# Toeplitz blocks of a depthwise convolution copied channel by channel before they are loaded as weights

**Profiler page.** One profiled execution on the slowest core, in us unless ns is written; L12 is line 12 of the kernel. 1 busy time (PEld: TensorE's weight loads), 2 busy tenths in 40 slices (PEclk: granted clock), 3 DMA queues, 4 the chain that ended last, 5 costly groups with the idle time before them and its releaser, 6 DMA issues.

```text
span 4193.6 us, 65087 instructions; the slowest of 8 cores (4173.0 to 4193.6 us)
## 1 busy us (share of the span) xinstructions
PE 4083.6 (97%) x22538; PEld 2246.1 (54%) x22538; DVE 2073.9 (49%) x3834; ACT 1478.3 (35%) x2369; POOL 775.3 (18%) x888
## 2 busy tenths in 40 slices
PE   6999999999979999999999999999999999999999
PEld 3444456666634444444444555555566665555555
DVE  2222245555554645455544555555555555555554
ACT  3444422222234444443433333333333333333333
POOL 1111122232333434343433000000000000000000
PEclk9999999999989999999999999999999999999999
DMA  8668566757496767777663811111101111111110
GB/s 189 161 164 172 143 162 187 206 179 217 153 249 145 192 153 191 156 185 154 179 164 112 237 51 51 51 52 41 40 28 46 52 51 51 51 51 51 51 37 30
DMA packets 488656, 507.14 MB, mean 121 GB/s; under 512 B 387154, under 2 KB 408658, under 8 KB 475824
## 3 DMA queue, kind: packets, MB, share of 16 engines
q1 hardware_dynamic: 438720, 331.71, 30.8%
q0 software_dynamic: 49616, 171.27, 14.8%
HBM read 336.25 MB, written 196.67 MB: 127 GB/s over the span
## 4 chain that ended last, share of the span: by engine, by line
PE 94%; DMA 2%; SPq 1%; DVE 1%; issue 1%; ACT 1%; POOL 0%; ACTq 0%; DVEq 0%; POOLq 0%
PE pb L273 65%; PE pb L455 14%; PE pb L274 9%; PE pb L350 4%; PE pb L287 1%; DMA toe<-wpt 0%; SPq L1057 0%; PE pb L338 0%; DMA VT<-norm_g 0%; ACT nT L486 0%; DMA cr<-crs 0%; SPq L1130 0%; DMA n2s<-n2r 0%; ACT sig L504 0%; DVE hgr L659 0%
## 5 line engine op out<-in xcount | busy, mean ns | idle before, releaser
L818 DVE SCALAR_TENSOR_TENSOR cc<-pb,FT,cc 128x257 f32<-128x257 f32 (+1 forms) x1408 | 583.6, 477 | 408.8 <-ACT cc L590 407.5
L273 PE MATMUL pb<-n2w,wgt 128*128 128x257 bf16 x4928 | 641.4, 274 | 2.6 <-DVE actf L840 2.6
L455 PE MATMUL pb<-wdn,actf 128*128 128x512 bf16 x2816 | 610.4, 379 | 0.0
L273 PE MATMUL pb<-n2w,wvl 128*128 128x512 bf16 x2464 | 593.9, 381 | 3.2 <-DVE cc L818 3.2
L273 PEld LDWEIGHTS pb<-n2w,wgt 128*128 128x128 bf16 x4928 | 482.8, 98 | 139.5 <-issue 3.4
L455 PEld LDWEIGHTS pb<-wdn,actf 128*128 128x128 bf16 x2816 | 275.7, 98 | 332.1
L885 POOL TENSOR_TENSOR rstd<-ms,mhalf 128x1 f32<-128x1 f32 (+1 forms) x144 | 88.4, 614 | 1739.9 <-DVE ms L878 1315.9
L588 ACT ACTIVATE cc<-pb,FT 128x256 f32<-128x256 f32 x352 | 198.4, 564 | 512.3 <-PE pb L274 512.3
L273 PEld LDWEIGHTS pb<-n2w,wvl 128*128 128x128 bf16 x2464 | 241.6, 98 | 223.3 <-issue 5.8
L873 DVE TENSOR_TENSOR hr<-pb,hr 128x512 f32<-128x512 f32 x128 | 88.5, 692 | 420.3 <-PE pb L455 420.3
L992 POOL TENSOR_TENSOR merged<-gA,gB 128x512 bf16<-128x512 f32 x128 | 203.3, 1588 | 389.3 <-DVE gB L777 389.1
(11 more groups left out here) (133 smaller groups left out, 5549.5 us busy)
## 6 DMA issues: line engine op xcount, KB each, us to landing
crs<-cout SPq DMA_DIRECT2D x16, 2064.0 KB, 14.2
nT<-nts SPq DMA_DIRECT2D x32, 1024.0 KB, 10.2
xr<-x SPq DMA_DIRECT2D x64, 512.0 KB, 6.5
hs<-xr POOLq DMA_DIRECT2D x64, 512.0 KB, 5.4
hr<-hs SPq DMA_DIRECT2D x64, 512.0 KB, 3.5
out<-hr POOLq DMA_DIRECT2D x64, 512.0 KB, 3.0
xb<-x SPq DMA_DIRECT2D x15, 2048.0 KB, 16.7
toe<-wpt SPq DMA_DIRECT2D x32, 768.0 KB, 7.4
```

The costliest lines, as they stand in the source:

```text
L273: pe.matmul(ps, lhsT=lhsT(kb), rhs=rhs(kb), start=(kb == 0), stop=False)
L455: ins = pe.matmul(pb[:], lhsT=actf[:, (NFB * t + fb) % NA, j * 128:(j + 1) * 128], rhs=wdn[fb // 8][:, fb % 8, half * T:(half + 1) * T], s ...
L818: dve.scalar_tensor_tensor(out=c[:, a:b], in0=ps[:, lo:lo + b - a], scalar=w, in1=c[:, a:b], op0=ALU.mult, op1=ALU.add).then_inc(*V.step(key))
```

**Old kernel.**

- median of 3 executions: 4193.69 us (4193.2 to 4376.81)
- profiled execution, its own time: 4194.68 us
- its span, slowest core: 4193.6 us
- spans of the 8 cores: 4173.0 to 4193.6 us
- mean granted clock, 8 cores: 0.993 to 0.995
- TensorE matmuls busy, weight loads busy: 4083.6 us (97%), 2246.1 us (54%)
- VectorE, ScalarE, GpSimd busy: 2073.9, 1478.3, 775.3 us
- chain that ended last: matmuls of the convolution (line 350): 4% of the span
- first and last convolution matmul: 582.8 and 1134.8 us
- 700 to 1000 us: PE, DVE, ACT, POOL busy: 296.03, 168.95, 66.47, 88.83 us
- 700 to 1000 us: granted clock, share of the DMA engines: 0.99, 0.67

**Reference program.**

```python
def spatial_gating(u, v, ln_g, ln_b, w_s, b_s):      # u, v: gelu of (B, S, 1024)
    v = layer_norm(v, ln_g, ln_b)
    vc = v.reshape(bsz, s // 128, 128, 8, 128)
    mixed = jnp.einsum("hij,bnjhd->bnihd", w_s, vc) + b_s.T[:, :, None]
    return u * mixed.reshape(bsz, s, 1024)

def conformer_conv(a, g, dw_w, dw_b, ln_g, ln_b):    # dw_w: (31, 1024), x: (B, 4096, 1024)
    h = a * jax.nn.sigmoid(g)
    h = depthwise_conv(h, dw_w, dw_b)                # centred, one filter of 31 taps per channel
    h = layer_norm(h, ln_g, ln_b)
    return jax.nn.silu(h)
```

**Change tried.** ScalarE copies each block of `toe` (position by channel) into `toc` (channel by position), in three parts of 10, 10 and 12 channels. The matmul reads 128 adjacent columns of `toc`: the channel's 96 and the 32 that follow (the next channel's, or zeros behind a part), whose 32 output rows nobody reads. `toc` is single; a part of the next block is copied when the last group that read the part is done. To make room, `ut` has four buffers where it had five, and `yo` is one ring of 12 slots, stored in four-slot pieces.

```diff
-        ut = [al("ut%d" % i, [128, T]) for i in range(5)]
+        ut = [al("ut%d" % i, [128, T]) for i in range(4)]
-        yo = [al("yo%d" % i, [128, 8, T], BF16) for i in range(2)]
+        yo = al("yo", [128, 12, T], BF16)
+        toc = al("toc", [128, 3 * (ST // 3) + 32 * ST], BF16)
...
+        PARTS = ((0, 10, 0), (10, 10, 10 * ST + 32), (20, 12, 20 * ST + 64))
+        toff = lambda c: c * ST + (0 if c < 10 else 32 if c < 20 else 64)
...
                 def conv(g):
                     b, c0, n = CG[g]
                     if c0 == 0:
-                        pe.wait_ge(*TOE[b % 2].upto(b))
+                        pe.wait_ge(*A.upto(("toc", b, 0)))
+                        if b == 0:
+                            pe.wait_ge(*V.upto("toc0"))
                         if b % 4 == 0:
                             pe.wait_ge(*HW[b // 4 % 2].upto(b // 4))
-                    h, w = hwin[b // 4 % 2], toe[b % 2]
+                    if c0 in (10, 20):
+                        pe.wait_ge(*A.upto(("toc", b, c0 // 10)))
+                    h = hwin[b // 4 % 2]
                     pb = bank(P8, ("conv", g))
                     for k in range(n):
-                        ins = pe.matmul(pb[0:ST, k * 86:(k + 1) * 86], lhsT=w[:, :, c0 + k], rhs=h[:, :, b % 4 * 32 + c0 + k], start=True, stop=True)
+                        ins = pe.matmul(pb[:, k * 86:(k + 1) * 86], lhsT=toc[:, toff(c0 + k):toff(c0 + k) + 128], rhs=h[:, :, b % 4 * 32 + c0 + k], start=True, stop=True)
...
+                def toe_cols(b, k):
+                    c0, n, off = PARTS[k]
+                    if k == 0:
+                        act.wait_ge(*TOE[b % 2].upto(b))
+                    if b:
+                        act.wait_ge(*P.upto(("conv", 7 * (b - 1) + (1, 3, 6)[k])))
+                    act.activation(out=toc[:, off:off + n * ST].rearrange("p (c m) -> p c m", c=n),
+                                   in_=toe[b % 2][:, :, c0:c0 + n].rearrange("p m c -> p c m"), func=AF.Copy).then_inc(*A.step(("toc", b, k)))
...
                             n = 8 * t + hd
-                            if n > 4:
-                                act.wait_ge(*G.upto(("ya", (n - 5) // 8, (n - 5) % 8)))
+                            if n > 3:
+                                act.wait_ge(*G.upto(("ya", (n - 4) // 8, (n - 4) % 8)))
                             act.wait_ge(*P.upto(("u", t, hd)))
-                            act.activation(out=ut[n % 5][:], in_=P8.of(("u", t, hd))[:], func=AF.Gelu_apprx_tanh).then_inc(*A.step(("u", t, hd)))
+                            act.activation(out=ut[n % 4][:], in_=P8.of(("u", t, hd))[:], func=AF.Gelu_apprx_tanh).then_inc(*A.step(("u", t, hd)))
+                        if t == 0 and m > 12:
+                            toe_cols(0, m - 13)
+                        for g in CONV.get(16 * t + m, ()):
+                            if g % 7 in (1, 3, 6) and g // 7 + 1 < 32:
+                                toe_cols(g // 7 + 1, (1, 3, 6).index(g % 7))
...
+                for (c0, n, off) in PARTS:
+                    dve.memset(toc[:, off + n * ST:off + n * ST + 32], 0.0).then_inc(*V.step("toc0"))
...
                     for hd in range(8):
                         n = 8 * t + hd
+                        if n % 4 == 0 and n > 11:
+                            pool.wait_ge(*YST[n // 4 % 3].upto(n // 4 - 3))
...
-                        pool.tensor_tensor(out=yo[t % 2][:, hd, :], in0=t1[n % 2][:], in1=ut[n % 5][:], op=ALU.mult).then_inc(*G.step(("ya", t, hd)))
+                        pool.tensor_tensor(out=yo[:, n % 12, :], in0=t1[n % 2][:], in1=ut[n % 4][:], op=ALU.mult).then_inc(*G.step(("ya", t, hd)))
...
                 def load_toe(b):
                     if b > 1:
+                        sp.wait_ge(*A.upto(("toc", b - 2, 2)))
                         sp.wait_ge(*V.upto(("conv", 7 * (b - 1) - 1)))
```

More of the change, by code:

```diff
@@ L250, in program @@
             ZERO, WPT = cnt("zero_stored"), cnt("taps_stored")
-            NTST, HGST, NTL, YST = pair("nt_stored"), pair("hg_stored"), pair("nt_landed"), pair("ya_stored")
+            NTST, HGST, NTL, YST = pair("nt_stored"), pair("hg_stored"), pair("nt_landed"), pair("ya_stored", 3)
             HW, TOE, CRST = pair("hwin_landed"), pair("toe_landed"), pair("conv_stored")
@@ L684, in prog_dve @@
                                                          in1=sgb_rep[:, hd * 128:(hd + 1) * 128], op0=ALU.mult, op1=ALU.add).then_inc(*V.step(("bh", g4)))
+                dve.wait_ge(*P.upto(("g", N - 1, 1, 3)))
+                dve.wait_ge(*HGST[0].upto(N - 2))
+                dve.wait_ge(*HGST[1].upto(N - 1))
+                for (c0, n, off) in PARTS:
+                    dve.memset(toc[:, off + n * ST:off + n * ST + 32], 0.0).then_inc(*V.step("toc0"))
                 def conv_ev(g):
@@ L954, in prog_pool @@
                         power(("vrs3", 0, 0), ("vr3", 0, 0), vrs[:, 0:1], vr[:, 0:1], 1)
-                    if t > 1:
-                        pool.wait_ge(*YST[t % 2].upto(t - 2))
                     for hd in range(8):
                         n = 8 * t + hd
+                        if n % 4 == 0 and n > 11:
+                            pool.wait_ge(*YST[n // 4 % 3].upto(n // 4 - 3))
                         pool.wait_ge(*A.upto(("u", t, hd)))
                         pool.wait_ge(*V.upto(("mix", t, hd)))
-                        pool.tensor_tensor(out=yo[t % 2][:, hd, :], in0=t1[n % 2][:], in1=ut[n % 5][:], op=ALU.mult).then_inc(*G.step(("ya", t, hd)))
+                        pool.tensor_tensor(out=yo[:, n % 12, :], in0=t1[n % 2][:], in1=ut[n % 4][:], op=ALU.mult).then_inc(*G.step(("ya", t, hd)))
                         if t == N - 1 and hd in (0, 2):
@@ L964, in prog_pool @@
                             power(("vrs3", 0, j), ("vr3", 0, j), vrs[:, j:j + 1], vr[:, j:j + 1], 1)
-                    pool.wait_ge(*G.now())
-                    pool.dma_start(out=yas.ap()[t], in_=yo[t % 2][:]).then_inc(*YST[t % 2].step(t, 16))
+                        if hd % 4 == 3:
+                            pool.wait_ge(*G.upto(("ya", t, hd)))
+                            pool.dma_start(out=yas.ap()[t][:, hd - 3:hd + 1, :], in_=yo[:, n % 12 - 3:n % 12 + 1, :]).then_inc(*YST[n // 4 % 3].step(n // 4, 16))
                 ups = [(wb_up, w_up.ap()[0], r, c, FFN // 2) for r in range(8) for c in range(0, 2 * FFN, FFN // 2)] + [(wb_dn, w_down.ap()[0], r, 0, D) for r in range(22)]
@@ L1152, in prog_sp @@
                     load_x(0, j)
-                sp.wait_ge(*YST[0].upto(N - 2))
-                sp.wait_ge(*YST[1].upto(N - 1))
+                for k in range(2 * N - 3, 2 * N):
+                    sp.wait_ge(*YST[k % 3].upto(k))
                 sp.dma_start(out=g2_rep[:], in_=bass.AP(norm2_g, 0, [[0, 128], [1, D]])).then_inc(*REP3B.step("all", 16))
```

**Effect.** The edit cost 2.5% of the run time.

| | before | after |
|---|---|---|
| median | 4195.84 us | 4303.42 us |
| lowest, highest | 4193.2, 4376.81 us | 4295.46, 4306.25 us |
| ratio, 95% interval | | 1.0246 (1.0231 to 1.0262) |
| profiled execution, its own time; span | 4194.68; 4193.6 us | 4306.25; 4305.2 us |
| first and last convolution matmul | 582.8, 1134.8 us | 584.4, 1244.9 us |

The kernel became 2.5% slower, and the stage of the convolution holds 108.5 of the 111.6 us by which the two spans differ.

The account below looks back on a forecast made before the run. The prediction took TensorE as the bound from 582 to 1135 us, with 1024 small convolution matmuls between long ones. It summed 4193.7 - 8 (faster matmuls) + 20 + 54 (ScalarE's waits) = 4260 us, range 4185 to 4325.

Parts of the forecast that it names:

- The gain of the faster weight load: Convolution's matmuls on TensorE, 582 to 1135 us: 0 to 15 ns saved on each of 1024, say 8 us.
- The reason given: Convolution matmuls on TensorE: 86 moving columns 256 bytes apart hold the array about 150 ns; the change leaves them alone.
- ScalarE's standing time: ScalarE waiting for toe before a block's first copy: 8 us or more on about 10 blocks, about 16 on six.
- the sum's cost of the waits: TensorE losing time while ScalarE waits for toe: 20 us on about 10 blocks plus 54 us on six, 74 us.
- The copy behind each wait: ScalarE's work in the convolution stretch: 96 copies of about 1 us, which fit.
- TensorE's standing: TensorE's loss behind ScalarE's waits: some 2 us on about 10 blocks, about 9 us on six blocks.
- The rival: Convolution matmuls: slow load sets the 158 ns pace; about 60 ns saves 100 us, giving 4168 us; no separate chance.
- The smaller rings: Buffers in the convolution: the smaller u ring delays an evacuation by half a microsecond, within the banks' slack.

**Why the prediction was right in its direction and too low by 43 us.**

The prediction said 4260 us: a gain of 8 us on TensorE, against 74 us made by a wait on ScalarE. Measured were 4303 us. The direction was right, but the prediction itself gave "slower by over 2%", which came, a chance of 0.37 and "within 2%" 0.55.

- **The main cause of the slowdown** is that wait. ScalarE's first copy of a block stands in its program between two evacuations and needs a load that SyncE's queue issues only when the last group of the block two before it has been evacuated, at times behind a window load besides. ScalarE stood 188.3 us for `toe` in 26 waits, the longest 19.7 us; in the stage TensorE stood idle for 105.8 us (5.7 before). With the load issued one block earlier and everything else of the change kept, the kernel took 4176.5 and 4179.3 us, 125 us less than with the change as it is and 0.5% less than before. With the wait alone put into the kernel before, it took 4287.5 us, 89 us more.
- **The gain of the faster weight load** was put at 0 to 15 ns for each of 1024 matmuls, 8 us. It was 16 us, just above that range: the pace of ten in a row went from 158 to 145 ns although the load's record fell from 253 to 110 ns, and some 50 places behind a mixing step gained 0.1 us each, which the prediction did not have. The reason given, that the 86 moving columns lie 256 bytes apart and hold the array for about 150 ns themselves, held: with adjacent moving columns in their place the pace fell to 38 ns; with adjacent moving columns and the old strided weights it stayed at 150 ns. Two operands were slow by nearly the same amount and overlapped; the change mended one.
- The Trainium skill (Advanced Engine Details and Errata, SBUF Cachelines) says that SBUF is read in lines of 16 bytes and that a penalty is paid when each access falls into another line. The traces agree: 145 ns for 86 columns 256 bytes apart, 38 ns for 86 adjacent ones.
- The Trainium skill (TensorE: Matmul & The Clock Gate, Weight-path perf modes — Fast Weight Load (FWL) and DoubleRow) ties the fast weight load to exactly 128 weights of a type other than FP32. The trace agrees as far as it goes: 110 ns on average for 128 adjacent columns, 253 ns for 96 strided ones; no run here parts the count from the spacing.
- **ScalarE's standing time** was put at 10 blocks of some 8 us and six of about 16 us, 176 us in all; 188.3 us were measured, 100.4 of them in the six blocks behind a window load and the rest in 20 shorter waits, twice as many as counted.
- **The step that failed is the sum's cost of the waits**, 74 us: it was 125 us. Two things were missing in it. The copy behind each wait was counted as time that fits on ScalarE; it takes 1.83 us on average for 960 columns, and it lies between the end of the wait and the first evacuation. TensorE's standing was put at 54 us for the six long waits and 20 us for the others; in the changed kernel it was 77.9 and 27.9 us, 106 in all, and with the wait alone, without a copy, 61.4 and 13.5 us, 75 in all. That this 75 agrees with the 74 is in part luck, as the two errors cancel. The PSUM banks covered 6.3 us of each long wait without the copy and 3.7 us with it. What the copies cost in all, 32 to 37 us with 31 us of idle time in it, is known by subtraction.
- **The second thing missing** is that idle time costs more than itself; the prediction put that at nothing. After the idle time TensorE ran with a granted clock of 0.54, seven matmuls taking 2.94 us instead of 1.69; the clock of the stage fell from 1.00 to 0.91. The books of the stage: 108.5 us longer = 100 us more idle - 16 us pace + 25 us for the clock, the last being what remains, and near the 24 us that 1446 long matmuls cost whose mean rose from 381 to 398 ns.
- **The rival**, that the slow load sets the pace and 100 us are gained, needed a moving operand that is not slow as well. It was not what happened.
- **The smaller rings** were said to cost nothing, and did: added to the wait alone they left the time at 4285 us, against 4287.5 without them.

**What to carry to other kernels.**

Before an operand of small matmuls is made faster, look at what the other one takes: the pace shows in the distance from one matmul's start to the next, not in the record of the load, and of two overlapped times of about 150 ns each both have to go. When work is put into the program of an engine that empties banks, its waits count more than its length: ask when the data it waits for is issued, and on which queue behind what; here a load that could have gone out one block earlier turned a gain of 0.5% into a loss of 2.5%. And price idle time of TensorE by more than its length.

**What the runs showed of the hardware that was not expected.**

- A ScalarE copy of 128x960 BF16 elements that lie 64 bytes apart took 1.83 us on average and one of 128x1152 took 2.16 us, so about 1.8 ns for each further element; a pass over 1024 adjacent FP32 elements took 1.06 us in all.
- Matmuls of 86 columns 256 bytes apart, with 128 adjacent weight columns, took 144 ns each at a granted clock of 0.50 as at 1.00. With 96 strided weight columns ten of them took 1.72 us at 0.50 and 1.58 us at 1.00.
- With strided weights, five such matmuls took 0.87 us behind the short mixing matmuls and 0.77 us behind the long ones; with adjacent weights the place made no difference.
- Matmuls of 86 adjacent moving columns with a fresh load of 128 adjacent weight columns each ran at 38 ns apiece, although a single load's record is about 0.1 us long.
- The issue of one window load (11,008 rows of 256 bytes in two transfers) held SyncE's queue for 15.84 us in the kernel after, and the 16 KB transfer behind it took another 6.74 us to issue.
